# The retention core beside the value and gate projections, and experts gathered in pairs with split rows

**Profiler page.** The page is one execution under the profiler, slowest core; times in us unless marked ns, Lnnn a source line. Parts: engine busy times, 40 slices in busy tenths (PEclk is TensorE's granted clock), DMA queues, the critical chain, the costliest instruction groups (busy, mean ns, idle before and its releaser), DMA issues.

```text
span 2382.4 us, 30421 instructions
## 1 busy us (share of the span) xinstructions
PE 2293.2 (96%) x12590; PEld 1841.3 (77%) x12590; DVE 1706.3 (72%) x1769; ACT 1355.1 (57%) x1362; POOL 19.1 (1%) x40
## 2 busy tenths in 40 slices
PE   7989999899899999999999999998998999998998
PEld 7867998787676767667677667675878998887997
DVE  6455554455788888888888888886776775776874
ACT  3433443354577767767676776774455654455663
POOL 2000000000000000000000000000000000000000
PEclk9999999999899999999999999998999999999999
DMA  8534555432699999989898999994333555323552
GB/s 312 193 106 142 187 184 194 146 119 87 251 340 347 335 356 341 376 316 375 318 373 331 362 348 344 350 341 184 124 103 127 178 192 182 135 95 113 189 179 87
DMA packets 99585, 557.94 MB, mean 234 GB/s; under 512 B 8960, under 2 KB 9136, under 8 KB 54128
## 3 DMA queue, kind: packets, MB, share of 16 engines
q1 hardware_dynamic: 96576, 546.41, 63.1%
q0 software_dynamic: 2864, 9.51, 1.2%
HBM read 554.83 MB, written 1.05 MB: 233 GB/s over the span
## 4 chain that ended last, share of the span: by engine, by line
PE 90%; DVE 5%; ACT 3%; issue 1%; DMA 0%; SPq 0%; DVEq 0%; ACTq 0%
PE bank L526 41%; PE bank L626 19%; PE bank L625 19%; ACT w_high L1163 1%; DVE ring_r L1639 1%; PE bank L823 1%; PE bank L837 1%; PE bank L851 1%; DVE arena_r L1930 1%; PE bank L564 1%; PE bank L579 1%; ACT xT_r L1384 1%; PE bank L960 1%; PE bank L980 0%; PE bank L751 0%
## 5 line engine op out<-in xcount | busy, mean ns | idle before, releaser
L1639 DVE TENSOR_TENSOR ring_r<-ring,w_high 128x2048 fp32r<-128x2048 f32 x519 | 1186.2, 2290 | 395.5 <-ACT w_high L1163 394.6
L1163 ACT ACTIVATE w_high<-ring 128x2048 fp32r<-128x2048 f32 x519 | 992.2, 1915 | 452.3 <-PE bank L526 452.2
L626 PE MATMUL bank<-w_high,arena_r 128*96 128x512 f32 (+1 forms) x2088 | 823.5, 394 | 0.0
L526 PE MATMUL bank<-w_high,arena_r 128*96 128x512 f32 (+1 forms) x1736 | 690.7, 398 | 12.1 <-issue 5.2
L625 PE MATMUL bank<-ring_r,arena_r 128*96 128x512 f32 (+1 forms) x1736 | 680.7, 392 | 0.0
L626 PEld LDWEIGHTS bank<-w_high,arena_r 128*96 128x96 f32 (+1 forms) x2088 | 357.7, 171 | 126.1
L526 PE MATMUL bank<-xT_r,w_high 128*128 128x256 f32 x1440 | 407.2, 283 | 13.5 <-DVE arena_r L1930 6.1
L526 PE MATMUL bank<-arena_r,w_high 128*128 128x256 f32 x1440 | 412.9, 287 | 0.0
L526 PE MATMUL bank<-xT_r,ring_r 128*128 128x256 f32 x1440 | 404.9, 281 | 0.0
L526 PEld LDWEIGHTS bank<-w_high,arena_r 128*96 128x96 f32 (+1 forms) x1736 | 291.1, 168 | 125.8 <-issue 17.4
L625 PEld LDWEIGHTS bank<-ring_r,arena_r 128*96 128x96 f32 (+1 forms) x1736 | 291.8, 168 | 106.8 <-issue 1.9
(11 more groups left out here) (288 smaller groups left out, 1503.4 us busy)
## 6 DMA issues: line engine op xcount, KB each, us to landing
ring<-in_moe_up SPq DMA_DIRECT2D x224, 1024.0 KB, 4.9
ring<-in_moe_w_out SPq DMA_DIRECT2D x112, 1024.0 KB, 5.0
ring<-in_w_up SPq DMA_DIRECT2D x44, 1024.0 KB, 4.8
ring<-in_ffn_up SPq DMA_DIRECT2D x22, 1024.0 KB, 4.8
ring<-in_w_down SPq DMA_DIRECT2D x22, 1024.0 KB, 4.9
ring<-in_ret_vg SPq DMA_DIRECT2D x16, 1024.0 KB, 4.9
ring<-in_w_attn SPq DMA_DIRECT2D x12, 1024.0 KB, 5.4
ring<-in_ffn_w_out SPq DMA_DIRECT2D x11, 1024.0 KB, 4.9
```

Of the source, the lines that this page charges most:

```text
L526: ins = nc.tensor.matmul(*args, **kw)
L626: return nc.tensor.matmul(o, xl, wh, start=False, stop=stop)
L1163: nc.scalar.activation(w_high[:, i % HIGHS, :], ring[:, i % SLOTS * SLOT:(i % SLOTS + 1) * SLOT], ACT.Copy)\
L1639: tt(ring_low[:, at], ring[:, at], w_high[:, i % HIGHS, :].bitcast(F32), ALU.subtract)\
```

**Timings so far.**

| | before |
|---|---|
| median of 3 runs | 2384.32 us |
| the profiled execution, its own time | 2384.14 us |
| span of the profile | 2382.4 us |
| TensorE matmul busy | 2293.2 us (96%) |
| VectorE busy | 1706.3 us (72%) |
| ScalarE busy | 1355.1 us (57%) |
| HBM traffic over the span | 233 GB/s |
| chain that ended last | TensorE 90%, VectorE 5%, ScalarE 3% |

**Reference program.**

```python
def retention_mixer(x, w_in, w_out):
    q, k, v, g = jnp.split(x @ w_in, [D_MODEL, 2 * D_MODEL, 2 * D_MODEL + RET_V_WIDTH], axis=-1)
    # 4 heads; q, k: 256 wide, rotated; v: 512 wide
    ...
    # over chunks of 64 tokens: decayed scores times values, plus a carried state
    ...
    mu = jnp.mean(of, axis=-1, keepdims=True)
    var = jnp.mean(jnp.square(of - mu), axis=-1, keepdims=True)
    o = ((of - mu) * lax.rsqrt(var + LN_EPS)).reshape(b, s, RET_V_WIDTH)
    return (jax.nn.silu(g) * o) @ w_out

def moe_swiglu(x, w_router, w_in, w_out):
    top_val, top_idx = lax.top_k(xt @ w_router, TOP_K)
    top_w = jax.nn.softmax(top_val, axis=-1)
    gates = jnp.sum(jax.nn.one_hot(top_idx, N_EXPERTS) * top_w[..., None], axis=1)
    for e in range(N_EXPERTS):
        y = y + gates[:, e:e + 1] * swiglu(xt, w_in[e], w_out[e])   # 1024 -> 2 x 3584 -> 1024
```

**Modification.** Retention: the scores and the values go out between the matmuls of the token tiles, the scores of heads 0 to 2 in the first pair and of head 3 in the second, the values of head j-1 in pair j, into the four sum banks instead of the tile banks. VectorE normalises each head into g_tok in the next steps, ScalarE puts the activated gate into `acted`, and each head is gated, transposed and split after the pair that follows its gate; the transposes of the last head stand inside the output projection.

Experts: x_tok is split once into tok_high and tok_low (fp32r). One gather serves a pair of experts: 192 columns, 32 fp32r matmuls, every second expert, ahead of the fifth chunk of the down projection, and none after the last expert. The expert's output rows are split into rows_high and rows_low (VectorE has a new subtraction for that), and the scatter is two fp32r matmuls where one float32 matmul stood. The transposed choices of both experts are made in group 2 of the first of the pair.

```diff
-            for _ in range(2 * RET_V // HALF):
-                token_tiles()
-            all_taken()
...
+            def ret_beside(j, i):
+                if j == 0:
+                    ret_scores(i - 1)
+                if j == 1 and i == 1:
+                    ret_scores(RET_H - 1)
+                if 1 <= j <= RET_H and i == 2:
+                    ret_values(j - 1)
+
+            for j in range(2 * RET_H):
+                token_tiles(lambda i: ret_beside(j, i))
+                if j > RET_H:
+                    ret_turn(j - RET_H - 1)
+
+            def ret_part(k):
+                if k == 0:
+                    pe.wait_ge(ret_o_taken, TB * RET_H)
+                if k == 3:
+                    ret_turn(RET_H - 1)
+                if k % 4 == 0:
+                    pe.wait_ge(flow.tile_taken, ret_turned[k // 4])
+
+            down((og_high, og_low), RET_ROWS, ret_part)
```

The two helpers that this calls, new as well:

```diff
+            def ret_values(h):
+
+                pe.wait_ge(ret_p_ready, h + 1)
+                pe.wait_ge(flow.tile_taken, heads_in + TB * (h + 1))
+                if h:
+                    pe.wait_ge(ret_o_taken, TB * h)
+                v = [ret_v[:, b, h * HALF:(h + 1) * HALF] for b in range(TB)]
+                nc.tensor.matmul(sums[2][:], ret_p[:, h, 0:P], v[0], start=True, stop=True)
+                nc.tensor.matmul(sums[3][:], ret_p[:, h, P:S], v[0], start=True, stop=False)
+                nc.tensor.matmul(sums[3][:], ret_p[:, h, S:S + P], v[1], start=False, stop=True).then_inc(ret_o_ready, 1)
...
+            def ret_turn(h):
+
+                pe.wait_ge(og_ready, TB * (h + 1))
+                transposes(lambda b, d: g_tok[:, b, h * HALF + d * P:h * HALF + (d + 1) * P], 4)
+                ret_turned.append(n["tile"].value)
```

The experts on TensorE:

```diff
-            def gather(i):
+            def gather():
 
                 pe.wait_ge(flow.choice_ready, n["choice"].next())
-                for half in range(2):
+                for j in range(4):
                     bank = open_tile()
-                    for q in range(4):
-                        f = 4 * half + q
+                    for q in range(2):
+                        f = 2 * j + q
                         for b in range(TB):
-                            last = nc.tensor.matmul(bank[:, q * CAP:(q + 1) * CAP], x_tok[:, b, f * P:(f + 1) * P],
-                                                    choice[:, i, b, :], start=(b == 0), stop=(b == TB - 1))
+                            for t in (tok_high, tok_low):
+                                last = nc.tensor.matmul(bank[:, q * 2 * CAP:(q + 1) * 2 * CAP], t[:, b, f * P:(f + 1) * P],
+                                                        choice[:, b, :, :].rearrange("p i j -> p (i j)"),
+                                                        start=(b == 0 and t is tok_high), stop=(b == TB - 1 and t is tok_low))
                     last.then_inc(flow.tile_ready, 1)
...
                 for b in range(TB):
                     for h in range(2):
-                        nc.tensor.matmul(acc[2 * b + h][:], choiceT[0:CAP, i, b, :], rows_e[0:CAP, h * HALF:(h + 1) * HALF],
-                                         start=True, stop=True).then_inc(flow.sum_ready, 1)
...
+                        cols = slice(h * HALF, (h + 1) * HALF)
+                        nc.tensor.matmul(acc[2 * b + h][:], choiceT[0:CAP, i, b, :], rows_high[0:CAP, cols],
+                                         start=True, stop=False)
+                        nc.tensor.matmul(acc[2 * b + h][:], choiceT[0:CAP, i, b, :], rows_low[0:CAP, cols],
+                                         start=False, stop=True).then_inc(flow.sum_ready, 1)
...
-                    if g == GATHER_AT:
-                        gather(1 - i)
-                        following = n["tile"].value
+                    if g == TURN_AT and i == 0:
+                        turn_choices()
...
+                    if k == GATHER_AT and i == 1 and follow:
+                        gather()
```

More of the change, by code:

```diff
@@ L330, in program @@
         og_ready = sem("og_ready")
+        ret_s_ready = sem("ret_s_ready")
+        ret_p_ready = sem("ret_p_ready")
+        ret_o_ready = sem("ret_o_ready")
+        ret_o_taken = sem("ret_o_taken")
         z_ready = sem("z_ready")
@@ L703, in _, with ret_scores @@
                 feature_tile()
-            for _ in range(2 * RET_V // HALF):
-                token_tiles()
-            all_taken()
-            first = n["tile"].value
-            for h in range(RET_H):
+            heads_in = n["tile"].value
+            def ret_scores(h):
+                if h == 0:
+                    pe.wait_ge(flow.tile_taken, heads_in)
+                if h >= 2:
+                    pe.wait_ge(ret_p_ready, h - 1)
                 q, k = headT[:, 2 * h:2 * h + 2, :], headT[:, KT + 2 * h:KT + 2 * h + 2, :]
-                bank = open_tile()
+                bank = sums[h % 2]
                 for c in range(2):
@@ L726, in _ @@
[L726 to L730, removed]
+                last.then_inc(ret_s_ready, 1)
+            def ret_values(h):
[3 more added lines that the diff above has]
+                    pe.wait_ge(ret_o_taken, TB * h)
+                v = [ret_v[:, b, h * HALF:(h + 1) * HALF] for b in range(TB)]
+                nc.tensor.matmul(sums[2][:], ret_p[:, h, 0:P], v[0], start=True, stop=True)
+                nc.tensor.matmul(sums[3][:], ret_p[:, h, P:S], v[0], start=True, stop=False)
+                nc.tensor.matmul(sums[3][:], ret_p[:, h, S:S + P], v[1], start=False, stop=True).then_inc(ret_o_ready, 1)
@@ L836, in scatter, with expert @@
                     for h in range(2):
-                        nc.tensor.matmul(acc[2 * b + h][:], choiceT[0:CAP, i, b, :], rows_e[0:CAP, h * HALF:(h + 1) * HALF],
-                                         start=True, stop=True).then_inc(flow.sum_ready, 1)
-            def expert(i, gathered, before=None):
+                        cols = slice(h * HALF, (h + 1) * HALF)
[3 more added lines that the diff above has]
+                                         start=False, stop=True).then_inc(flow.sum_ready, 1)
+            def expert(i, before=None, follow=True):
                 hidden, turned = {}, {}
-                pe.wait_ge(flow.tile_taken, gathered)
-                following = None
+                gathered = n["tile"].value
                 def turn_over(g):
@@ L856, in expert @@
                 for g in range(EG):
-                    for _ in range(2):
+                    for up in range(2):
                         bank = open_tile()
@@ L862, in expert @@
                                 k = 4 * part + kk
-                                last = mm3(bank[0:CAP, :], (chosen_high[:, i, k, :], chosen_low[:, i, k, :]), w,
+                                if i == 0 and g == 0 and not up and k % 2 == 0:
+                                    pe.wait_ge(flow.tile_taken, gathered - 3 + k // 2)
+                                last = mm3(bank[0:CAP, :], (chosen_high[:, k, i, :], chosen_low[:, k, i, :]), w,
                                            slice(kk * HALF, (kk + 1) * HALF), k == 0, k == KT - 1)
@@ L888, in expert @@
                         k += 1
-                return following, n["sum"].value
+                return n["sum"].value
             assert n["chunk"].value == MOE
-            gather(0)
-            gathered, down_done = n["tile"].value, None
+            pe.wait_ge(tok_split, TB)
+            gather()
+            down_done = None
             for e in range(EXPERTS):
-                gathered, down_done = expert(e % 2, gathered, down_done)
+                down_done = expert(e % 2, down_done, e < EXPERTS - 1)
             scatter((EXPERTS - 1) % 2, down_done)
@@ L904, in _ @@
                 n_main, n, flow = n, Counts("tile", "sum", "chunk", "choice"), crowd
-                gather(0)
-                pe.wait_ge(crowd.tile_taken, n["tile"].value)
+                gather()
                 with pe.Fori(0, (PASSES - 1) * EXPERTS // 2) as turn:
-                    n.enter(turn, choice=2, **PAIR_TURN)
+                    n.enter(turn, choice=1, **PAIR_TURN)
                     for i in range(2):
-                        _, down_done = expert(i, n["tile"].value)
-                        scatter(i, down_done)
+                        scatter(i, expert(i))
                     pe.wait_ge(crowd.sum_taken, n["sum"].value)
@@ L1183, in _ @@
                 n["tile"].next()
-            for j in range(2 * RET_V // HALF):
+            act.preload_act_table(ACT.Sqrt)
+            for j in range(2 * RET_H):
+                h = j - RET_H
+                highs(RET_VG + 2 * j + 3)
+                if 1 <= j <= RET_H:
+                    n["var"].more(TB)
+                    act.wait_ge(var_ready, n["var"].value)
+                    at = j % 2 * TB
+                    nc.scalar.activation(std[:, 4:4 + TB], mean_var[:, at:at + TB, 1], ACT.Sqrt,
+                                         bias=eps[:, 0:1]).then_inc(std_ready, 1)
```

(153 more changed lines are left out.)

54 lines of the change are left out of this document (27 added, 27 removed).

**After the run.** Faster: a run takes 1.6% less time than it did.

The changed kernel takes 2347.14 us, the median of 4 runs (2346.15 to 2348.26), against 2384.79 us (4 runs) for the kernel before in the same session. The ratio is 0.9844 with a 95% interval of 0.9827 to 0.9861: 37.7 us less.

What follows compares the result with a forecast made beforehand. TensorE was taken to bound the kernel in both places. Retention 16, gathers 17 and scatters 13 us sum to 46 us, less 3 us for the DMA: 2341 us, between 2330 and 2355 us.

Steps and rivals of the forecast that it cites:

- Retention, 16 us forecast: Between last gate projection and output projection: of 36.9 us without weights 19.6 stay as work, 17 go, less bank waits: 16.
- 1 or 2 us for pairs of tiles that wait for banks: In the retention: 1 or 2 us lost where a pair of tiles waits for its banks while ScalarE does the gates.
- Gathers, 17 us forecast: In the experts: eight gathers behind the first, 29.9 us, become three that take 13 us, 17 us saved.
- the forecast 4.3: In the experts: one new gather of 32 fp32r matmuls of 192 columns takes under 4.7 us, likely 4.3.
- Scatters, 14 us forecast: In the experts: eight scatters, each eight fp32r matmuls of 512 columns, save 1.8 us apiece, 14 us.
- 1 us for the last split of the rows: After the last expert: nothing hides the row split, which takes 1 us off the scatters' gain.
- the 1.8 forecast: In the experts: each scatter falls from 3.62 us to 1.8 us, saving 1.8 us.
- what may take some back, 3 us for the DMA: Whole kernel: DMA share nears 0.96, little reserve for a late chunk, VectorE gets more too; 3 us taken off the gain.
- The strongest way to a slower kernel: Projections and experts: waits hold up VectorE's weight splits, 5 us per pair and 10 us net in experts, about 2418 us; slower 0.03.

**Why the prediction was right, and where it was not.**

The main cause of the measured outcome: TensorE bounds the kernel, and the change removed time in which it stood still, ran at half its clock or did small products in a costly form. In the retention, a stretch of 36.9 us without weights is gone, and its 20 us of work stand between the projections. In the experts, four gathers stand where nine did (18.8 us less) and a scatter takes 1.95 instead of 3.46 us (10.6 us less for seven), and a new wait for tile banks takes 6.8 us of that back. The two halves add up. With the retention's part alone the kernel took 2367.1 us (18.6 us less), with the experts' part alone 2367.4 us (18.3 us less); together 2347.1 us (37.7 us less). The forecast was 2341 us between 2330 and 2355, a gain of 43 us for the 37.7 measured.

**Retention, 16 us forecast: right, in mechanism and size.** The forecast was TensorE's stretch without weights less the work that TensorE does in it, less 1 or 2 us for pairs of tiles that wait for banks. The first matmul behind this layer, that of the experts' router, starts 16.9 us earlier in the trace, and with this part alone the kernel took 18.6 us less. In the stretch from 150 to 195 us TensorE's busy time rose from 32.4 to 45.0 us and the mean granted clock from 0.85 to 1.00. The 1 or 2 us for banks did not show: TensorE waits nowhere between 60 and 195 us.

**Gathers, 17 us forecast: right, at a price read too high.** One gather of 192 fp32r columns takes 3.71 us, less than the forecast 4.3, and as much as the float32 one of 96 columns (3.74 us). Eight gathers behind the first have become three: 29.9 less 11.1 is 18.8 us. The 4.3 us came from a start every 0.147 us, read as the pace of 256 columns; but from 40 to 80 us the trace holds 201 matmuls of 256 columns and 71 of 512. In the stretch of 256 columns alone the starts are 0.117 us apart, and in the new gather 0.111 us. No run isolates the gathers; their gain is a count times a measured length.

**Scatters, 14 us forecast, less 1 us for the last split of the rows: right in mechanism, too large in size.** One takes 1.95 us instead of 3.46 by the starts, so it saves 1.5 us and not the 1.8 forecast, 10.6 us for seven. With the float32 scatter put back alone the kernel took 8.0 us more. The last scatter, at half clock, saves about 3.1 us, but the forecast gave the row split ahead of it 1 us and it costs 3.6: the wait went from 3.0 to 6.5 us, because VectorE first splits two weight chunks and only then the rows:

```profile
1586.47 4.49 DVE L1705 TENSOR_TENSOR ring_r<-ring,w_high 128x2048 fp32r<-128x2048 f32 x2 [4.21 <-ACT w_high L1212]
1590.88 1.48 DVE L1926 TENSOR_TENSOR arena_r<-bank,arena_r 96x512 fp32r<-96x512 f32 x2
```

So at the last scatter nothing was gained (0.5 us lost), and the scatters gave about 10 us for the 13.

**The step that failed: what may take some back, 3 us for the DMA.** The loss was 6.8 us, and in another place. Gathers and scatters were forecast at 30 us together, and the trace shows 22.5 us less in the experts. The transposes of the two choices, which stood behind a gather before, now stand alone after group 2. Two tiles more in a row use up the four tile banks, and TensorE waits 1.7 us for VectorE's product, once per pair of experts: 6.8 us. The 18.8 us of the gathers and the 10.6 of the scatters, less the 0.5 lost at the last one and these 6.8, make 22.1 of the 22.5 us. Behind this wait stands a second obstacle: ScalarE's copy of a choice waits 2.1 us for VectorE and holds up the rounding of the next weight chunk. With the two transposes one group apart, the banks were free, but the kernel took 2354.2 us, 7.0 us more, with 12.8 us more of waits for split weights; with ScalarE's copy moved behind its next rounding alone, 2347.7 us, nothing gained; with both, 2339.7 us, 7.5 us less. In this last kernel the DMA brought 362 GB/s at a share of 0.97, against 353 GB/s and 0.94 in the same stretch of the changed one, so the DMA had the reserve that the forecast doubted. Before the change the same steps existed too (one choice per expert), but they stood beside 3.7 us of gather, in which TensorE needs no weights. There a wait of 0.15 us behind them was all that showed:

```profile
1055.82 0.38 PE L828 MATMUL bank<-ident,xT 128*96 128x128 f32 x2
...
1061.91 0.45 PE L526 MATMUL bank<-w_high,arena_r 128*96 128x512 f32 x1 [0.15 <-DVE ring_r L1639]
```

The forecast counted a gather as cost alone. That the gather hid these steps is read from the rows; no run takes it away by itself.

Against the forecast 43 us for both parts stand, up to the end of the experts, 16.9 + 22.5 = 39.4 us in the trace, less 2.6 us by which the two layers behind the experts, with the same code, ran longer. The forecast had no term for them. They come with the experts' part (737.3 and 737.4 us in the two kernels without it, 740.1 to 740.9 in the six with it), and their cause is open. Small differences are open too: an undisturbed group of the up projection took 11.33 or 11.43 us instead of 11.46. That the forecast came within about 6 us of the measured time is partly luck: the retention and the gathers gave more than forecast, the scatters about 3 us less, and the loss named was not the one that came.

The strongest way to a slower kernel, waits between the projection matmuls holding up the weight splits, did not come in the retention: with the core beside the projections TensorE had no wait at all between 60 and 195 us. In the experts waits of this kind came, and were outweighed: without them the kernel took 7.5 us less.

**What to carry to other kernels.**

Where small products stand in a stretch of their own because each waits for another engine, put them between the large ones: the gain is the stretch less TensorE's own work in it, and the rows of that stretch told it ahead to about 3 us here (16 forecast, 16.9 in the trace, 18.6 in the time). Where a step is taken away from a place, ask what it hid there: the transposes of a choice and the copy behind them left a wait of 0.15 us beside 3.7 us of gather, and one of 1.7 us where two of them stood alone. And when a wait has two causes in a row (banks, then the order of an engine's queue), an edit that takes one away can make the kernel slower; look at the queue of the engine in the middle before calling the first theory wrong.

**What the runs showed of the hardware.**

A gather of 32 fp32r matmuls with 192 columns took 3.71 us and one of 16 float32 matmuls (32 instructions) with 96 columns 3.74 us. An instruction started every 0.111 us in the first and every 0.112 us in the second: an fp32r matmul of twice the columns cost as much as one of the two instructions of a float32 one, so twice the tokens came free even with the data split in two.

A float32 matmul of 512 columns took 3.46 us / 4 = 0.865 us in a scatter, an fp32r one 0.23 us from start to start in a weight product, a factor of 3.7. The Trainium skill, "FP8 and Floating Point Precision", section "TensorE Precision Notes", says "True FP32: 4 passes through PE array". The factor of 3.7 in this trace is near those four.

In the fastest kernel, at a DMA share up to 0.97 and 362 GB/s, the table of waits of the experts has no wait of TensorE, VectorE or ScalarE that ended with a weight chunk's landing; each wait of TensorE for weights ended with VectorE's split.
